# Attention matmuls of a hybrid decoder trunk: half-array pairs replaced by whole-array matmuls on zero-padded keys and values

### Which function is being tuned?

```python
def banded_sink_attention(q, k, v, sinks, bias_hqk, valid):
    # 128 queries against the previous and the current block of 128 keys
...
    scores = jnp.einsum('bnqhgd,bnkhd->bnhgqk', qb, kb).astype(jnp.float32) * scale
    scores = scores + bias_hqk[None, None]
    scores = jnp.where(valid[None, :, None, None], scores, -1e30)
...
    m = jnp.maximum(jnp.max(scores, axis=-1, keepdims=True), s_sink)
    e = jnp.exp(scores - m)
    denom = jnp.sum(e, axis=-1, keepdims=True) + jnp.exp(s_sink - m)
    probs = (e / denom).astype(v.dtype)
    out = jnp.einsum('bnhgqk,bnkhd->bnqhgd', probs, vb)

...
    h = jnp.einsum('bsd,dc->bsc', x, w_in) + b_in
    q, k, v, g_attn, u_pool, g_pool = jnp.split(h, SPLIT_POINTS, axis=-1)
    a = banded_sink_attention(q, k, v, sinks, bias_hqk, valid) * jax.nn.silu(g_attn)
    b = multiscale_pool(u_pool, w_pool, pool_scale) * jax.nn.silu(g_pool)
    mix = jnp.einsum('bsc,cd->bsd', jnp.concatenate([a, b], axis=-1), w_out)
    ple = jax.nn.sigmoid(jnp.einsum('bsd,de->bse', x, w_gate_ple)) * jnp.einsum('bsp,pd->bsd', p_i, w_ple)
    return layer_norm(DEEPNORM_ALPHA * x + mix + ple, ln_gain, ln_bias)
```

### Which lines change?

Keys are kept as `[2, 7*128]` per partition: part 0 holds head 0 in partitions 0 to 63 and zeros below, part 1 holds head 1 in partitions 64 to 127 and zeros above. One matmul of 128 rows and 512 moving columns then gives the scores of both heads, in one PSUM bank. Values get a second copy dimension with zeros in the other head's 64 columns, so that four matmuls of 128 x 128 accumulate into all 128 output partitions. Two memsets at the start write the zeros; the eviction of k is two instructions of 64 partitions. To make room, the gate of the pooling branch has one tile where it had two (its last one borrows a tile of the attention gate), and the value biases of layers 2 and 3 are loaded later over those of layers 0 and 1.

```diff
--- before.py
+++ after.py
@@ -195,14 +195,14 @@
     rxh = A.alloc(24576)
     rab = A.alloc(24576)
     ET = A.new([16, 256], BF16)
-    KT = A.new([7 * 128], BF16)
-    VT = A.new([7, 128], BF16)
+    KT = A.new([2, 7 * 128], BF16)
+    VT = A.new([7, 2, 128], BF16)
     WS = A.new([NSLOT, 2048], BF16)
     Q_off = A.alloc(2 * 1280)
     SC = A.new([2, 2, 257], F32)
     PR = A.new([2, 2, 256], BF16)
     PTT = A.new([2, 2, 256], BF16)
-    gt_off = A.alloc(5 * 2560)
+    gt_off = A.alloc(4 * 2560)
     u_off = A.alloc(2624)
     t_off = A.alloc(2 * 1344)
     pt_off = A.alloc(2560)
@@ -211,7 +211,7 @@
     COLS = A.new([L, NCOL], F32)
     HALF = A.new([L, 24], F32)
     SINK = A.new([L, 8, 2], F32)
-    VB = A.new([L, 128], F32)
+    VB = A.new([2, 128], F32)
     FLAG = A.new([8], F32)
     NEGF = A.new([1], F32)
     INVC = A.new([4, 16], F32)
@@ -229,7 +229,7 @@
     def ring(s):
         return psum_t[:, 2 * s:2 * s + 2, :].rearrange("p a b -> p (a b)")
 
-    score_bank = psum_t[:, 4:6, :]
+    score_bank = psum_t[:, 4, :]
     spare_bank = psum_t[:, 4:6, :].rearrange("p a b -> p (a b)")
     turn_bank = psum_t[:, 6, 0:256].bitcast(BF16).rearrange("p (a b) -> p a b", a=2)
     stat_bank = psum_t[:, 6, :]
@@ -255,7 +255,7 @@
     def big_tile(p, k):
 
         if p is first:
-            return A.view(gt_off + k * 3072 if k < 4 else rxh, [768], F32)
+            return A.view(gt_off + k * 3072 if k < 3 else rxh, [768], F32)
         return A.view(gt_off + k * 2560, [p.N], F32)
 
     def gate_a(p, j):
@@ -265,7 +265,7 @@
         return big_tile(p, 2)
 
     def gate_p(p, jb):
-        return big_tile(p, 3 + jb % 2)
+        return big_tile(p, 3 if jb < 7 else 0)
 
     def q_tile(p, j):
         if p is first:
@@ -287,7 +287,9 @@
         return A.view(gt_off + (k * 3072 if p is first else k * 2560), [2, p.N], BF16)[:, dch % 2, :]
 
     def diag_tile(q, k):
-        return A.view(gt_off + 5120 + k * q.N * 4, [q.N], F32)
+        if k and q is first:
+            return A.view(rxh + 20480, [q.N], F32)
+        return A.view(gt_off + 5120 + k * 2560, [q.N], F32)
 
     def r_tile(q):
         return A.view(rab + 20480, [q.N], F32)
@@ -354,7 +356,7 @@
     stat_mm = sig("stat_mm", rows)
     spread_mm = sig("spread_mm", [(p, k) for p in passes for k in ("r", "mr")])
 
-    k_out = sig("k_out", passes)
+    k_out = sig("k_out", [(p, hd) for p in passes for hd in range(2)])
     q_out = sig("q_out", [(p, j) for p in passes for j in range(8)])
     u_out = sig("u_out", u_order)
     th_out = sig("th_out", th_users)
@@ -366,7 +368,7 @@
     spread_out = sig("spread_out", [(p, k) for p in passes for k in ("r", "mr")])
     ln_out = sig("ln_out", rows)
 
-    init = sig("init", ["one", "onef", "ident", "half0", "half1", "half2", "sink", "negf"])
+    init = sig("init", ["one", "onef", "ident", "half0", "half1", "half2", "sink", "negf", "zerok", "zero"])
     table = sig("table", ["et"])
     v_out = sig("v_out", passes)
     carry = sig("carry", [(p, w) for p in passes if p.half == "A" for w in "kv"])
@@ -394,6 +396,7 @@
     we_in = [Landing(nc, stack, "in_we%d" % k) for k in range(2)]
     wp_in = Landing(nc, stack, "in_wp")
     pt_in = Landing(nc, stack, "in_pt")
+    vb_in = [Landing(nc, stack, "in_vb%d" % l) for l in range(L)]
     out_done = Landing(nc, stack, "out")
     NCONST = 6
 
@@ -414,7 +417,7 @@
                 return
             p, kind, idx = through[n - 2]
             if kind == "k":
-                pe.wait_ge(*k_out[p])
+                pe.wait_ge(*k_out[p, 1])
             elif kind == "v":
                 pe.wait_ge(*v_out[p])
             elif kind == "q":
@@ -526,11 +529,8 @@
                 pe.wait_ge(*score_in[sub_before(p, n) + (1,)])
             if n == 0 and no[p]:
                 pe.wait_ge(*b_out[prev(p), 7])
-            for hd in range(2):
-                half = slice(64 * hd, 64 * hd + 64)
-                mm = pe.matmul(score_bank[:, hd, 0:256], lhsT=q_tile(p, j)[half, i * 128:(i + 1) * 128],
-                               rhs=KT[half, i * 128:(i + 2) * 128], start=True, stop=True)
-            mm.then_inc(*score_mm.up((p, n)))
+            pe.matmul(score_bank, lhsT=q_tile(p, j)[:, i * 128:(i + 1) * 128], rhs=KT[:, :, i * 128:(i + 2) * 128], start=True,
+                      stop=True).then_inc(*score_mm.up((p, n)))
 
         def turns(p, n):
             P = PR[:, sub_no[p, n] % 2]
@@ -557,9 +557,8 @@
                 pe.wait_ge(*a_out[sub_before(p, n)])
             for kc in range(2):
                 for hd in range(2):
-                    half = slice(64 * hd, 64 * hd + 64)
-                    mm = pe.matmul(value_bank[half, 0:128], lhsT=VT[:, i + kc, half], rhs=PT[:, hd, kc * 128:(kc + 1) * 128],
-                                   start=(kc == 0), stop=(kc == 1))
+                    mm = pe.matmul(value_bank[:, 0:128], lhsT=VT[:, i + kc, hd, :], rhs=PT[:, hd, kc * 128:(kc + 1) * 128],
+                                   start=(kc == 0 and hd == 0), stop=(kc == 1 and hd == 1))
             mm.then_inc(*value_mm.up((p, n)))
 
         def stats(p, d):
@@ -625,8 +624,12 @@
             n = th_no[key]
             tile = gate_a(p, idx) if kind == "ga" else gate_p(p, idx)
             act.wait_ge(*chunk_mm[key])
-            if idx > 1:
-                act.wait_ge(*(a_out[p, (idx - 1) * p.nb - 1] if kind == "ga" else b_out[p, idx - 2]))
+            if kind == "ga" and idx > 1:
+                act.wait_ge(*a_out[p, (idx - 1) * p.nb - 1])
+            if kind == "gp" and 0 < idx < 7:
+                act.wait_ge(*b_out[p, idx - 1])
+            if kind == "gp" and idx == 7:
+                act.wait_ge(*a_out[p, 7 * p.nb - 1])
             act.activation(out=tile, in_=bank(key)[:, 0:p.N], func=AF.Identity,
                            bias=col(p, (C_GA if kind == "ga" else C_GP) + idx)).then_inc(*gate_in.up(key))
             if n:
@@ -663,8 +666,12 @@
                         act.wait_ge(*carry[q, "k"])
                     elif q is not None:
                         act.wait_ge(*score_mm[last_sub(q)])
-                    act.activation(out=KT[:, p.key0 * 128:p.key0 * 128 + p.wide], in_=bank(key)[:, 0:p.wide], func=AF.Identity,
-                                   bias=col(p, C_K)).then_inc(*k_out.up(p))
+                    elif no[p] == 0:
+                        act.wait_ge(*init["zero"])
+                    for hd in range(2):
+                        half = slice(64 * hd, 64 * hd + 64)
+                        act.activation(out=KT[half, hd, p.key0 * 128:p.key0 * 128 + p.wide], in_=bank(key)[half, 0:p.wide], func=AF.Identity,
+                                       bias=COLS[half, p.l, C_K:C_K + 1]).then_inc(*k_out.up((p, hd)))
                 elif s.kind == "q":
                     act.wait_ge(*chunk_mm[key])
                     if s.idx > 1:
@@ -800,7 +807,7 @@
             dve.tensor_copy(out=SC[:, k, :, 256], in_=SINK[:, p.l, j, :]).then_inc(*score_in.up((p, n, "sink")))
             dve.wait_ge(*score_mm[p, n])
             for hd in range(2):
-                dve.tensor_tensor_reduce(out=SC[:, k, hd, 0:256], in0=score_bank[:, hd, 0:256], in1=pair[:, hd, :], scale=-0.125,
+                dve.tensor_tensor_reduce(out=SC[:, k, hd, 0:256], in0=score_bank[:, hd * 256:hd * 256 + 256], in1=pair[:, hd, :], scale=-0.125,
                                          scalar=SINK[:, p.l, j, hd:hd + 1], op0=ALU.add, op1=ALU.min,
                                          accum_out=NEGM[:, k, hd:hd + 1]).then_inc(*score_in.up((p, n, hd)))
 
@@ -877,7 +884,9 @@
                               op0=ALU.mult).then_inc(*init.up("half%d" % k))
         dve.tensor_scalar(out=SINK, in0=SINK, scalar1=-1.0, scalar2=None, op0=ALU.mult).then_inc(*init.up("sink"))
         dve.tensor_scalar(out=NEGF, in0=FLAG[:, 0:1], scalar1=-1.0, scalar2=BIG, op0=ALU.add, op1=ALU.mult).then_inc(*init.up("negf"))
-        dve.wait_ge(*init["negf"])
+        dve.memset(KT.rearrange("p a b -> p (a b)"), 0.0).then_inc(*init.up("zerok"))
+        dve.memset(VT.rearrange("p a b c -> p (a b c)"), 0.0).then_inc(*init.up("zero"))
+        dve.wait_ge(*init["zero"])
         pooled = []
         for p in passes:
             q = prev(p)
@@ -895,8 +904,12 @@
                     if q is not None:
                         dve.wait_ge(*value_mm[last_sub(q)])
                     nv = p.wide // 128
-                    dve.tensor_tensor(out=VT[:, p.key0:p.key0 + nv, :], in0=bank((p, "v", 0))[:, 0:p.wide].rearrange("p (a b) -> p a b", a=nv),
-                                      in1=VB[:, p.l, :].unsqueeze(1).broadcast_to([128, nv, 128]), op=ALU.add).then_inc(*v_out.up(p))
+                    if p.l >= 2 and p.half == "A":
+                        dve.wait_ge(*vb_in[p.l].nth(1))
+                    halves = VT.rearrange("p n a (b c) -> p n (a b) c", b=2)[:, p.key0:p.key0 + nv, 0:4:3, :]
```

(12 more changed lines are left out.)

### What did one profiled run look like?

How to read it: one execution, slowest core, us unless ns; L and a number is a source line. 1 busy time by engine, 2 the same in 40 slices (tenths; PEclk the granted TensorE clock), 3 DMA queues, 4 the chain that set the end, 5 groups by cost and what they waited for, 6 DMA issues and landing times.

```text
span 2743.1 us, 59076 instructions; the slowest of 8 cores (2735.0 to 2743.1 us)
## 1 busy us (share of the span) xinstructions
PE 2613.4 (95%) x20001; PEld 1472.2 (54%) x20360; DVE 1535.8 (56%) x4489; ACT 1137.4 (41%) x2441; POOL 382.7 (14%) x718
## 2 busy tenths in 40 slices
PE   5999999999999999999999999999999999999994
PEld 3555556555565555655555444455555555555552
DVE  1556621556565566645556566645565567655645
ACT  0444422444444444534445344534444444444444
POOL 1111111111111111111111111111111221111110
PEclk9999999999999999999999999999999999999997
DMA  9666567767576665676656877776666999966664
GB/s 167 117 113 113 84 121 116 130 120 124 93 118 109 106 104 96 112 119 101 107 97 108 135 128 129 129 119 107 105 104 98 154 167 158 155 101 106 107 120 120
DMA packets 115875, 323.62 MB, mean 118 GB/s; under 512 B 12544, under 2 KB 41600, under 8 KB 115456
## 3 DMA queue, kind: packets, MB, share of 16 engines
q0 software_dynamic: 105888, 299.35, 66.8%
q1 hardware_dynamic: 9696, 20.47, 2.4%
HBM read 610.69 MB, written 8.39 MB: 226 GB/s over the span
## 4 chain that ended last, share of the span: by engine, by line
PE 92%; issue 3%; DVE 2%; DMA 2%; ACT 1%; POOL 0%; DVEq 0%; ACTq 0%; POOLq 0%
PE psum L453 59%; PE psum L486 18%; PE psum L545 3%; PE psum L499 3%; PE psum L561 2%; PE psum L531 2%; DMA arena<-mask 2%; PE psum L463 1%; PE psum L514 1%; PE psum L571 1%; PE psum L580 1%; DVE arena L865 1%; DVE arena L869 0%; ACT arena L641 0%; DVE arena L859 0%
## 5 line engine op out<-in xcount | busy, mean ns | idle before, releaser
L453 PE MATMUL psum<-arena 128*128 128x512 bf16 (+5 forms) x10863 | 1677.7, 309 | 55.8 <-DVE arena L878 18.6
L453 PEld LDWEIGHTS psum<-arena 128*128 128x128 bf16 x11120 | 898.5, 98 | 744.4 <-issue 64.0
L803 DVE CUSTOM_DVE_ANT_0 arena<-psum,arena 128x256 f32<-128x256 f32 x608 | 270.8, 482 | 520.8 <-PE psum L531 520.4
L486 PE MATMUL psum<-arena 128*128 128x512 bf16 (+3 forms) x3498 | 544.9, 310 | 13.2 <-DVE arena L823 5.3
L486 PEld LDWEIGHTS psum<-arena 128*128 128x128 bf16 x3584 | 291.7, 98 | 228.8 <-issue 16.2
L694 ACT ACTIVATE arena<-arena 128x257 f32<-128x257 f32 x608 | 302.0, 500 | 27.7 <-DVE arena L803 25.0
L964 POOL DMA_DIRECT2D arena<-wA x272 | 144.4, 532 | 1142.4 <-PE psum L453 935.9
L630 ACT ACTIVATE arena<-psum,arena 128x640 f32<-128x640 f32 (+3 forms) x128 | 98.1, 767 | 343.3 <-PE psum L453 343.3
L949 DVE SCALAR_TENSOR_TENSOR arena<-psum,arena 128x640 f32<-128x640 f32 (+3 forms) x128 | 101.2, 791 | 231.6 <-PE psum L486 231.0
L641 ACT ACTIVATE arena<-psum 128x640 f32<-128x640 f32 (+3 forms) x128 | 86.6, 677 | 344.9 <-PE psum L453 344.9
L815 DVE TENSOR_SCALAR arena<-arena 128x256 bf16<-128x256 f32 x608 | 187.5, 351 | 61.6 <-DVE arena L810 53.5
(11 more groups left out here) (67 smaller groups left out, 1901.9 us busy)
## 6 DMA issues: line engine op xcount, KB each, us to landing
arena<-wA POOLq DMA_DIRECT2D x272, 512.0 KB, 5.3
arena<-wG POOLq DMA_DIRECT2D x128, 512.0 KB, 5.3
arena<-wO POOLq DMA_DIRECT2D x128, 512.0 KB, 5.4
arena<-wE POOLq DMA_DIRECT2D x128, 64.0 KB, 5.1
arena<-xT SPq DMA_DIRECT2D x4, 1536.0 KB, 12.7
arena<-xT SPq DMA_DIRECT2D x4, 1280.0 KB, 9.7
outT<-arena SPq DMA_DIRECT2D x16, 320.0 KB, 2.2
arena<-wP POOLq DMA_DIRECT2D x32, 128.0 KB, 5.8
```

Source lines behind the costliest of these rows:

```text
L453: mm = pe.matmul(out[:, c:d], lhsT=W[:, dc, :], rhs=xh(p, dc, a + c, a + d), start=(dc == 0), stop=(dc == DC - 1))
L486: mm = pe.matmul(out[:, a:b], lhsT=W[:, c, :], rhs=ab(p, c)[:, a:b], start=(k == 0), stop=(k == DC - 1))
L803: dve.tensor_tensor_reduce(out=SC[:, k, hd, 0:256], in0=score_bank[:, hd, 0:256], in1=pair[:, hd, :], scale=-0.125, scalar=SINK[:, p.l, j, ...
```

### How fast was the old version?

| what | value |
|---|---|
| time, 3 runs | 2868.95 us median, 2740.99 to 3079.38 |
| profiled execution, its own time | 2744.68 us |
| span of the slowest core | 2743.1 us |
| spans of the 8 cores | 2735.0 to 2743.1 us |
| granted TensorE clock, mean | 0.988 to 0.992 of full speed |
| TensorE matmul busy | 2613.4 us (95%) |
| TensorE weight load busy | 1472.2 us (54%) |
| VectorE, ScalarE, GpSimd busy | 56%, 41%, 14% |
| share of the DMA engines in the weight queue | 66.8% |
| chain that ended last | TensorE 92%, issue 3%, VectorE 2%, DMA 2%, ScalarE 1% |

### What was predicted before the run?

TensorE's matmul queue was taken to set the end. Savings of 304 x 0.10 at the scores and 243 x 0.12 at the values, about 59 us off 2744.7, gave 2686 us, range 2668 to 2715.

### Faster or slower?

The kernel now needs 1.5% less time.

The changed kernel is 1.6% faster: ratio 0.9845 to the kernel before, 95% interval 0.9808 to 0.9882; the fastest execution took 2699.19 us against 2740.25. (The medians of all executions, 2703.46 and 2756.7 us, hold some that were disturbed; the comparison leaves those out.) The forecast was 2686 us, range 2668 to 2715.

What follows compares the result with a forecast made beforehand.

Steps and rivals of the forecast that it cites:

- TensorE's queue counts in full: TensorE's matmuls are 92% of the chain that ended last, so its gains count in full while other engines keep slack.
- Half-array score matmuls pay a pause of 0.10 us in front: At the scores of each attention block, 0.10 us goes with the change of array shape, 304 x 0.10.
- The rival: Scores as two whole-array matmuls: 304 fewer matmuls and loads brought the gain, so 18 to 29 us slower; no chance given.
- The values gain about 0.12 us each: Values after the transposes: four matmuls take 0.22 us and about 0.12 us goes per block, 243 x 0.12.
- a fifth of the blocks: Blocks where values follow scores directly: only about 0.11 us goes in all, for scores and values together.
- The other parts cost little: K eviction, single pooling gate tile and memsets cost little: hidden behind the v chunk, earlier mixing and the first loads.
- the strongest way to a slower kernel: Single gate tile makes ScalarE wait, holding a ring bank; TensorE loses over 1 us at 64 pooling gates, about 2810 us.
- The 2% line: Whole kernel, forecast 2.1% below the profiled execution: faster by over 2% 0.51, within 2% 0.44, slower 0.05.

### Why was the prediction right in direction and range, and where its sum missed?

The main cause of the measured outcome: TensorE pauses for about 0.1 us each time the shape of the array changes (from 128 x 128 to tiles of 64 rows or 64 columns, and back), and the change took these pauses out of a queue that sets the end of the kernel. With half-array scores alone put back into the changed kernel it took 2722.75 us, with half-array values alone put back 2723.55, against 2699.19 us for the fastest execution of the changed kernel; by the median cores of the profiled executions each is 20 us and both together 41 us. The page TensorEngine Tiling (Array Packing) of the Trainium skill states, in Key Properties, that changing the tiling mode drains TensorE. The traces agree: the way from the last matmul ahead to 304 groups of scores sums to 59.7 us before and 33.0 after.

- **TensorE's queue counts in full, as long as the other engines keep their slack.** The first half held: the span fell by 40.6 us, and the distances between the starts of TensorE's matmuls account for 39.2 of them. The condition did not hold everywhere, see below.
- **Half-array score matmuls pay a pause of 0.10 us in front and then cost as much as one whole-array matmul of 512 columns.** It held: forecast 304 x 0.10 = 30 us, measured 26.7. The rival, that 304 fewer matmuls and weight loads bring the gain, fell: with two whole-array matmuls per block on padded keys, as many as before, the kernel took 2699.33 us.
- **The values gain about 0.12 us each where they stand apart from the scores, 29 us in all.** A little too much. A group that follows the transposes saves 0.093 us on entering. Its four matmuls now run one after the other, where two and two ran side by side (25.3 to 50.9 us inside the groups, 0.084 us each), and on leaving the pause disappears: the way to the 150 chunks directly behind values outside embedding and map slots fell from 22.7 to 8.7 us, 0.093 each. That makes 0.10 us. The 37 groups that directly follow the scores save nothing on entering (0.210 us before, 0.216 after); the forecast had taken a fifth of the blocks for these, about 61.
- **The step that failed** is the condition "as long as the other engines keep their slack", taken as met without a look at the slots with the embedding. The sum treated the removal of a pause as a gain wherever it lay. In these slots the next chunk needs the bank that ScalarE's tanh (0.70 us for 640 columns) empties. Before the change 35 of the 120 chunks behind such slots started 0.25 us after the end of the tanh, after it 111: the pause was replaced by a wait. Of the 168 chunks behind slots with the embedding or a pooling map 130 come directly behind values. Had these saved 0.093 us each (12 us), and had the way to all 168 not grown by 4.0 us, the change would have brought about 57 us, against the 59 of the forecast; this is an estimate from the sums of the two traces. A run shows the larger part: with the tanh shortened to 64 columns on both sides (the rest of the embedding gate left out) the change was worth 50.8 us by the spans, against 40.6 with the full tanh, so about 10 of the 18 missing us lie there. About 5 more lie behind the maps, which is argued from the trace alone (46 of 48 chunks start 0.25 us behind a ScalarE instruction, 35 before); no run shortened those evictions. The last 2 or 3 are the sizes above. The Trainium skill warns in TensorEngine Tiling (Array Packing), PSUM Bottleneck, that after a fourfold speed-up of TensorE the copy out of PSUM may become the limit; there it is said of tiling, and here a smaller saving, from undoing it, met the same limit.
- **The other parts cost little.** Right: with both matmul forms put back and all the rest of the change kept, the ratio to the kernel before was 1.0017 (0.9987 to 1.0046). So the single pooling gate tile, named as the strongest way to a slower kernel, did not hold TensorE up.
- **The 2% line.** The forecast stood at 2.1% and gave faster by over 2% a chance of 0.51; 1.6% lies on the other side, within the 0.44 for no more than 2%. Direction and range held; by the spans the gain was 18 us smaller than forecast (40.6 against 59), most of it the part that the waits swallowed.

### What carries over to other kernels?

Short half-array matmuls strewn between whole-array ones pay for the change of shape at both ends. The two concurrent score matmuls of 256 columns had 0.1 us in front, and the next work started 0.21 us after them, as after one whole-array matmul of 512 columns. One whole-array matmul of 256 columns was followed after 0.11 us, so about half of the 0.21 looks like the second pause; that split is argued, no run separates it. It is the change that costs and not each half-array matmul: within a group of four values the second pair started 0.08 us after the first. For groups this short, padding with zeros was the cheaper form. It needs no extra column of moving data for the scores, but twice the memory for keys and values. The four values no longer run side by side, and that took back more than their entries saved (25.6 against 23.4 us), so all that they gained came from their exits.

Before a saving on TensorE is summed over all its places, ask at each place what the next matmul waits for: where a PSUM bank is released by another engine at a time counted from an earlier chunk, nothing saved between that chunk and the release is worth anything. An "idle before" of nearly zero does not show such a wait, as the modelled tail of the last matmul (0.17 us beyond the next start) covers it; the distance between starts, set against the end of the releasing instruction, does.

### What did the hardware show that was not expected?

A change between two half-array shapes cost no more than one back to the whole array: in the trace of before, where the values (128 rows, 64 columns) followed the scores (64 rows, 128 columns) directly, they started 0.22 us after them (1024.60 to 1024.82 us), and the transposes, for which the array is whole again, 0.21 us after them (1007.79 to 1008.00). From the end of the releasing tanh to the start of the chunk that needed the bank there were 0.25 us, to within 0.01 us, in 111 of the 120 embedding slots of the changed kernel. The mean granted clock of the slowest core fell from 0.990 to 0.986 of full speed, yet the steps inside the wide chunks summed to 1609.8 us before and 1608.5 after, so the clock explains none of the difference.
